# Turning a chunk's keys, b and values by whole channel tiles in the RWKV recurrence

## The chip, the cores and the metric

One Trainium2 chip, one core of it (core 0). The metric is the device time of one execution of the whole program in microseconds (us), lower is better; the time of a kernel is the median of its runs. Three runs of the kernel before gave 4095.45, 4096.24 and 4096.84 us.

## The reference

The program computes two blocks one after the other on 512 tokens of 1024 channels, all in float32. The first is a Conformer-like block (a gated convolution branch, an RWKV-7 time mix, a gated MLP with a short convolution), behind 16 meta tokens; the second has two layers of three attention or gating branches and a mixture of 16 experts. The change lies in one place, the recurrence of the time mix:

```python
def rwkv7_recurrence(r, decay, k, v, a, b):
    """All (B, T, H, N) float32. State S (B, H, N_v, N_k):
    S_t = S_{t-1} diag(decay_t) + (S_{t-1} a_t) b_t^T + v_t k_t^T ;  y_t = S_t r_t."""
    def step(s, inp):
        r_t, w_t, k_t, v_t, a_t, b_t = inp
        sa = jnp.einsum("bhvk,bhk->bhv", s, a_t)
        s = s * w_t[:, :, None, :] + sa[..., None] * b_t[:, :, None, :] + v_t[..., None] * k_t[:, :, None, :]
        y = jnp.einsum("bhvk,bhk->bhv", s, r_t)
        return s, y
    ...
```

There are 16 heads of 64 channels, and 528 positions.

## The kernel before

The program is written for five engines directly: each has its own list of instructions, in the order of the Python code, and they meet at semaphores (`wk_...` in the recurrence). Nothing reorders them.

**Layout.** r, k, v, a and b lie channel-major: a tile of 128 channels, that is two heads of 64, on the 128 partitions, and the positions along the row (`TP` = 576 columns a tile, 8 tiles). The recurrence takes 64 positions at a time, a chunk, and there are 9 (`NCH`). Head `(i, p0)` is tile `i`, partitions `p0` to `p0 + 63`. Nearly every product works on one head, 64 rows by 64 columns of TensorE, so four of them use different quarters of the array; `per_head`, `add_per_head` and `scores` go through the 16 heads in that pattern (`quads`). For tiles 0 to 3 input and output stand on the same half of the partitions, for tiles 4 to 7 on the other half (`other`).

**One chunk.** With the products of a key or b column against the chunk's rows (`scores_b`, `scores_k`) come the masked score matrices; a triangular system is inverted in five doublings, each a product `join` and a product `joined`, with a step of VectorE behind each (`join_y`, L3650; `join_x`, L3655) and copies by ScalarE (`join_take`); GpSimd multiplies the next level's masks (`wk_al`). Beside that chain the chunk before is finished: `solved`, `outputs_from_state`, `outputs`, `state_next`. At the end `rows_from_values` and `rows_from_state` start this chunk's own right-hand side.

**The turns.** Three operands are needed position-major too: `turn_v`, `turn_b`, `turn_k` bring v, b and k of the chunk from (channel, position) to (position, channel) by a product with the identity, one for each head, so 16 products of 64x64x64 a turn. The results fill half of banks 4 and 5 of PSUM (v and k the first 256 columns of each, b the second), and ScalarE copies them to `W_VT`, `W_BT`, `W_KT` (`chunk_take`, L3272) and raises `wk_ve`, `wk_be`, `wk_ke`. The same two banks hold the scores (512 columns each) in between, which VectorE masks (`mask`, L3628). `rows_from_values`, `outputs` and `state_next` read the turned operands.

**Order on TensorE.** For chunk n, with c = n - 1:

```python
            join(n, 1); solved(c); joined(n, 1); outputs_from_state(c)
            join(n, 2); turn_v(n); joined(n, 2); outputs(c)
            join(n, 3); scores_k(n); joined(n, 3); state_next(c)
            join(n, 4); turn_b(n); joined(n, 4); turn_k(n)
            join(n, 5); scores_b(n + 1); joined(n, 5)
            rows_from_values(n); rows_from_state(n)
```

ScalarE takes, in this order: `W_U`, join 1, `W_VT`, joins 2 and 3, `W_BT`, the outputs, `W_KT`, joins 4 and 5, `W_W`. Behind the last chunk come the eight tiles of `g_up` (L3049, L3050) and then, on semaphore `wk_o` of the last chunk, the loads of conv_out's weights into the ring of buffers that the recurrence used for its own tiles.

Of the kernel before, what the change touches and what calls it, by code (L numbers as in the profile page):

```python
# [9 lines left out]
ACT = mybir.ActivationFunctionType  # L10
# [3 lines left out]
P = 128  # L14
D = 1024
KT = D // P
# [6 lines left out]
HD = 64  # L23
# [3 lines left out]
CH = 64  # L27
PADT = CH - N_META
TP = T1 + PADT
# [167 lines left out]
def build(nc, I, out):  # L197
# [3 lines left out]
    def S(name):  # L201
        if name not in sems:
            sems[name] = nc.alloc_semaphore(name)
        return sems[name]

    A = ctx.enter_context(nc.sbuf_tensor("arena", [P, 53200], F32))
    PS = ctx.enter_context(nc.psum_tensor("psum", [P, 8, BANK], F32))

    def sb(off, n, p0=0, p1=P):
        return A[p0:p1, off:off + n]  # L210
# [11 lines left out]
    R_, K_, V_ = CS + KT * T1, CS + KT * T1 + KT * TP, CS + KT * T1 + 2 * KT * TP  # L222
    A_, B_ = V_ + KT * TP, V_ + 2 * KT * TP
# [5 lines left out]
    ident, ones_d, ones_h, mean_h = (sb(o, P) for o in (IDN, OND, BON, BOM))  # L229
# [75 lines left out]
    for l in range(DEPTH2):  # L305
        q = everything if l < DEPTH2 - 1 else xs_only
# [364 lines left out]
    def at(off, n, p0=0, p1=P):  # L671
        return A[p0:p1, off:off + n] if isinstance(off, int) else A[p0:p1, ds(off, n)]
# [199 lines left out]
    def layer(l):  # L872
# [1665 lines left out]
    NH = KT * CH  # L2538
    W_MB, W_MK, W_BT, W_KT, W_VT, W_XT = ([RING + o + u * n for u in range(2)] for o, n in (
        (0, 2 * NH), (4 * NH, 2 * NH), (8 * NH, NH), (10 * NH, NH), (12 * NH, NH), (14 * NH, NH)))  # L2540
    W_X, W_Y, W_W, W_U, W_G = (TMP + n * NH for n in range(5))
# [6 lines left out]
    QH, QW = KT // 2, KT // 2 * CH  # L2548
    own = lambda i, p0: p0
    other = lambda i, p0: p0 if i < QH else HD - p0  # L2550
    quads = [(i, p0) for g in range(QH) for i in (g, QH + g) for p0 in (0, HD)]
    in_two = lambda off: sb(off, NH).rearrange("p (b t) -> p b t", b=2)
    two_by_head = lambda off: sb(off, NH).rearrange("p (b i t) -> p b i t", b=2, t=CH)
# [8 lines left out]
    def head_at(off, i, p0):  # L2562
        return A[p0:p0 + HD, off + i * CH:off + i * CH + CH]

    def score_at(off, i, p0, part):
        c = off + (2 * i + part) * CH
        return A[p0:p0 + HD, c:c + CH]

    def chunk_at(off, c, i, p0):
        t = off + i * TP + c * CH  # L2570
        return A[p0:p0 + HD, t:t + CH]

    UB, UW, FC, F_ = R_, T1 + FFN_K - 1, B_, K_
    HALF = FT // 2
# [224 lines left out]
    def _(pe):  # L2799
# [116 lines left out]
        pe.wait_ge(S("prep_done"), KT)  # L2916
        pe.wait_ge(S("wk_g"), 1)

        def per_head(bank, part, out, *terms):
            for g in range(QH):  # L2920
                for j, (lhs, rhs) in enumerate(terms):
                    for i in (g, QH + g):
                        for p0 in (0, HD):
                            q, c = out(i, p0), part * QW + g * CH
                            mm = pe.matmul(PS[q:q + HD, bank + i // QH, c:c + CH], lhs(i, p0), rhs(i, p0),  # L2925
                                           start=(j == 0), stop=(j == len(terms) - 1))
            return mm

        def add_per_head(first, *terms):
            for g in range(QH):  # L2930
                for j, (lhs, rhs) in enumerate(terms):
                    for i in (g, QH + g):
                        for p0 in (0, HD):
                            mm = pe.matmul(PS[p0:p0 + HD, 6 + i // QH, g * CH:g * CH + CH], lhs(i, p0), rhs(i, p0),
                                           start=(first and g == 0 and j == 0), stop=not first, skip_group_check=True)
            return mm

        def scores(n, off, done):
            for i, p0 in quads:
                c, t, q = i % QH * 2 * CH, i * TP + n * CH, other(i, p0)  # L2940
                rows_and_keys = A[p0:p0 + HD, R_:R_ + 2 * (A_ - R_)].rearrange("p (g t) -> p g t", g=2)[:, :, t:t + CH]
                mm = pe.matmul(PS[q:q + HD, 4 + i // QH, c:c + 2 * CH], chunk_at(off, n, i, p0), rows_and_keys,
                               start=True, stop=True)
            mm.then_inc(S(done), 1)

# [4 lines left out]
            scores(n, B_, "wk_sb")  # L2950

        def scores_k(n):
            pe.wait_ge(S("wk_ve"), n + 1)
            scores(n, K_, "wk_sk")

        def turn(n, off, part, done):
            per_head(4, part, other, (lambda i, p0: chunk_at(off, n, i, p0), lambda i, p0: ident[p0:p0 + HD, p0:p0 + HD]))\
                .then_inc(S(done), 1)

        def turn_v(n):  # L2960
            pe.wait_ge(S("wk_x0"), n + 1)
            pe.wait_ge(S("wk_al1"), n + 1)
            pe.wait_ge(S("wk_mb"), 2 * n + 2)
            turn(n, V_, 0, "wk_tv")

        def turn_b(n):
            pe.wait_ge(S("wk_mk"), 2 * n + 2)
            turn(n, B_, 1, "wk_tb")

        def turn_k(n):  # L2970
            pe.wait_ge(S("wk_be"), n + 1)
            turn(n, K_, 0, "wk_tk")

        def join(n, level):
            if level == 1:
# [19 lines left out]
        def rows_from_values(c):  # L2995
            z = c % 2
            pe.wait_ge(S("wk_mk"), 2 * c + 2)
            pe.wait_ge(S("wk_ve"), c + 1)
            if c:
                pe.wait_ge(S("wk_oe"), c)  # L3000
                pe.wait_ge(S("wk_ga"), c)
            add_per_head(True, (lambda i, p0: score_at(W_MK[z], i, other(i, p0), 1),
                                lambda i, p0: head_at(W_VT[z], i, other(i, p0)))).then_inc(S("wk_wv"), 1)

        def rows_from_state(c):
            pe.wait_ge(S("wk_g"), c + 1)
            pe.wait_ge(S("wk_wv"), c + 1)
            add_per_head(False, (lambda i, p0: chunk_at(A_, c, i, p0), lambda i, p0: head_at(W_G, i, p0)))\
                .then_inc(S("wk_w"), 1)

        def solved(c):
            pe.wait_ge(S("wk_we"), c + 1)
            pe.wait_ge(S("wk_xte"), JOINS * (c + 1))
            per_head(6, 1, other, (lambda i, p0: head_at(W_XT[c % 2], i, p0), lambda i, p0: head_at(W_W, i, p0)))\
                .then_inc(S("wk_u"), 1)

        def outputs_from_state(c):
            pe.wait_ge(S("wk_ue"), c + 1)
            add_per_head(True, (lambda i, p0: head_at(W_G, i, p0), lambda i, p0: chunk_at(R_, c, i, p0))).then_inc(S("wk_os"), 1)

        def outputs(c):
            z = c % 2
            pe.wait_ge(S("wk_os"), c + 1)
            add_per_head(False, (lambda i, p0: head_at(W_VT[z], i, other(i, p0)), lambda i, p0: score_at(W_MK[z], i, other(i, p0), 0)),
                         (lambda i, p0: head_at(W_U, i, other(i, p0)), lambda i, p0: score_at(W_MB[z], i, other(i, p0), 0)))\
                .then_inc(S("wk_o"), 1)

        def state_next(c):
            z = c % 2
            pe.wait_ge(S("wk_ke"), c + 1)  # L3030
            pe.wait_ge(S("wk_be"), c + 1)
            per_head(6, 1, own, (lambda i, p0: head_at(W_KT[z], i, other(i, p0)), lambda i, p0: head_at(W_VT[z], i, other(i, p0))),
                     (lambda i, p0: head_at(W_BT[z], i, other(i, p0)), lambda i, p0: head_at(W_U, i, other(i, p0))))\
                .then_inc(S("wk_gp"), 1)

        g_rhs = lambda k, c0, cn: at(LO + (k + 1) * LW + 1 + c0, cn, 0, (P, 32)[k])
# [17 lines left out]
        for n in range(NCH):  # L3054
            c, now = n - 1, n > 0
# [96 lines left out]
    def _(act):  # L3152
# [117 lines left out]
        def chunk_take(dst, bank, part, ready, n, done):  # L3270
            act.wait_ge(S(ready), n + 1)
            nc.scalar.activation(in_two(dst), made_at(bank, part), ACT.Copy).then_inc(S(done), 1)  # L3272

        def turned_over(n, src, done):
            for p0 in (0, HD):
                q = HD - p0
                ins = nc.scalar.activation(A[q:q + HD, W_XT[n % 2] + QW:W_XT[n % 2] + NH], src(p0), ACT.Copy)
            ins.then_inc(S(done), 1)
# [25 lines left out]
        for n in range(NCH):  # L3304
            c, now = n - 1, n > 0
            if now:
                chunk_take(W_U, 6, 1, "wk_u", c, "wk_ue")
            join_take(n, 1)
            chunk_take(W_VT[n % 2], 4, 0, "wk_tv", n, "wk_ve")
            join_take(n, 2)  # L3310
            join_take(n, 3)
            chunk_take(W_BT[n % 2], 4, 1, "wk_tb", n, "wk_be")
            if now:
                outputs_take(c, "wk_ga")
            chunk_take(W_KT[n % 2], 4, 0, "wk_tk", n, "wk_ke")
            join_take(n, 4)
            join_take(n, 5)
            chunk_take(W_W, 6, 0, "wk_w", n, "wk_we")
            if n + 1 < NCH:
                first_take(n + 1)  # L3320
# [568 lines left out]
```

## Time and profile before

| | |
|---|---|
| median of the runs shown | 4096.24 us (4095.45 to 4096.84) |
| the profiled execution: span, which the page gives as its time | 4097.9 us, 64251 instructions |
| TensorE busy | 93% of the span |
| weight loads (PEld) | 62% |
| VectorE, ScalarE, GpSimd busy | 40%, 26%, 20% |
| mean granted TensorE clock | 0.976 |
| HBM | 164 GB/s over the span |
| the recurrence, first to last row of L2925 | 554 to 758 us |

A row of the profile names the line of the program, the engine and what it does. MATMUL rows (PE) and LDWEIGHTS rows (PEld) are counted apart; a product in float32 can have several of each. "Idle before" is how long the engine had nothing to do ahead of the instruction, and what the profile sees as ending it; "issue" says that it sees nothing. L2925, L2934 and L2942 are the matmuls of `per_head`, `add_per_head` and `scores`, so they stand for many steps of the recurrence; the time tells which.

### The profile page before, as it was taken

To read this page: it belongs to the slowest core of one execution; us is meant where nothing else is said; L and a number is where in the kernel's file an instruction comes from. 1 tells how busy PE (TensorE), PEld (TensorE's weight loads), DVE (VectorE), ACT (ScalarE), POOL (GpSimd) and SP (SyncE) were. 2 spreads that over 40 slices of the span, in tenths; PEclk is the share of its full clock that TensorE was granted. 3 is DMA by queue.
4 is the path that set the end of the run, shared out by engine and by line. 5 is a ranking of instruction groups with operands and counts; after the bars stand their busy time and mean duration, and the time that the engine had idled before them with its cause. 6 is when DMAs were issued, how large, how long until landed. Compare 5 with 4: busy or idle time off the path is not lost. (4 is left out here: it accounts for less than half of the span.)

```text
span 4097.9 us, 64251 instructions
## 1 busy us (share of the span) xinstructions
PE 3820.2 (93%) x27686; PEld 2540.4 (62%) x27686; DVE 1645.2 (40%) x2714; ACT 1053.5 (26%) x2220; POOL 807.7 (20%) x657
## 2 busy tenths in 40 slices
PE   8999977899999899989999799999989999979888
PEld 6777766687888666655555444444766688723322
DVE  2585765455444434446334300000535554411112
ACT  2112544312111223334211321121314341211111
POOL 2100012033550121212233101100322144300000
PEclk9999999999999899999999899999999999989999
DMA  3584300232233122010112499998220112399997
GB/s 116 180 304 165 87 26 4 90 121 96 84 90 85 54 72 70 27 42 21 53 51 103 177 399 410 410 412 354 81 90 27 42 49 105 121 376 426 427 427 306
DMA packets 196790, 673.79 MB, mean 164 GB/s; under 512 B 12174, under 2 KB 78414, under 8 KB 171678
## 3 DMA queue, kind: packets, MB, share of 16 engines
q1 hardware_dynamic: 190782, 649.76, 41.5%
q0 software_dynamic: 5728, 19.93, 1.6%
q8 instruction: 221, 3.62, 0.4%
q14 instruction: 59, 0.48, 0.0%
HBM read 647.50 MB, written 25.98 MB: 164 GB/s over the span
## 5 line engine op out<-in xcount | busy, mean ns | idle before, releaser
L559 PE MATMUL psum<-arena 128*128 128x264 f32 (+2 forms) x7120 | 1784.6, 413 | 14.2 <-DVE arena L627 6.5
L559 PEld LDWEIGHTS psum<-arena 128*128 128x128 f32 x7120 | 1350.0, 190 | 442.5 <-issue 11.3
L594 ACT ACTIVATE arena<-psum 128x256 f32<-128x256 f32 (+2 forms) x405 | 169.8, 419 | 930.4 <-PE psum L559 875.0
L1484 PE MATMUL psum<-arena 128*64 128x512 f32 x1536 | 345.3, 601 | 42.1 <-DMA arena<-in_w_e 39.1
L458 POOL TENSOR_TENSOR arena<-arena 128x512 f32<-128x512 f32 (+1 forms) x114 | 164.8, 1446 | 1016.2 <-PE psum L559 965.6
L1489 PE MATMUL psum<-arena 128*32 128x512 f32 x3072 | 347.6, 593 | 0.9 <-ACT arena L1851 0.7
L2439 DVE TENSOR_TENSOR arena<-arena,psum 128x512 f32<-128x512 f32 x32 | 22.0, 688 | 739.2 <-PE psum L1499 484.6
L1484 PEld LDWEIGHTS psum<-arena 128*64 128x64 f32 x1536 | 109.5, 138 | 264.5 <-issue 226.2
L386 PE MATMUL psum<-arena 128*128 128x265 f32 (+2 forms) x1120 | 256.9, 389 | 3.3 <-ACT arena L3187 3.3
L386 PEld LDWEIGHTS psum<-arena 128*128 128x128 f32 (+1 forms) x1120 | 210.2, 189 | 44.9 <-ACT arena L3187 3.7
L1489 PEld LDWEIGHTS psum<-arena 128*32 128x32 f32 x3072 | 98.5, 110 | 188.5 <-issue 172.0
L1499 PE MATMUL psum<-arena 128*32 128x256 f32 x3072 | 183.4, 379 | 0.0
L448 POOL TENSOR_TENSOR arena<-arena 128x512 f32<-128x512 f32 (+1 forms) x114 | 142.4, 1249 | 206.2 <-DMA arena<-in_w_rwkv_out 73.8
L614 DVE TENSOR_TENSOR arena<-arena,psum 128x264 f32<-128x264 f32 (+2 forms) x98 | 45.3, 462 | 340.7 <-PE psum L559 340.7
L1499 PEld LDWEIGHTS psum<-arena 128*32 128x32 f32 x3072 | 100.3, 110 | 106.4 <-issue 57.3
L3537 DVE SCALAR_TENSOR_TENSOR arena<-arena 128x528 f32<-128x528 f32 x240 | 164.8, 759 | 0.0
L627 DVE TENSOR_TENSOR arena<-arena,psum 128x256 f32<-128x256 f32 (+1 forms) x91 | 43.4, 483 | 266.6 <-PE psum L559 264.1
L450 POOL TENSOR_TENSOR arena<-arena 128x512 f32<-128x512 f32 (+1 forms) x114 | 141.8, 1244 | 9.0
L2925 PE MATMUL psum<-arena 64*64 64x64 f32 x4544 | 99.9, 230 | 43.7 <-issue 29.1
L451 POOL TENSOR_TENSOR arena<-arena 128x512 f32<-128x512 f32 (+1 forms) x114 | 140.3, 1231 | 0.0
L2462 DVE SCALAR_TENSOR_TENSOR arena<-psum,arena 128x512 f32<-128x512 f32 (+1 forms) x96 | 67.2, 706 | 181.8 <-PE psum L1448 165.9
L607 DVE TENSOR_TENSOR arena<-arena,psum 128x264 f32<-128x264 f32 (+2 forms) x98 | 45.1, 461 | 188.5 <-PE psum L559 167.2
(420 smaller groups left out, 4088.9 us busy)
## 6 DMA issues: line engine op xcount, KB each, us to landing
arena<-in_w_e SPq DMA_DIRECT2D x192, 2048.0 KB, 15.2
arena<-in_w_in SPq DMA_DIRECT2D x38, 2048.0 KB, 8.1
arena<-in_w_ada SPq DMA_DIRECT2D x24, 2048.0 KB, 11.7
arena<-in_ffn_up SPq DMA_DIRECT2D x22, 1024.0 KB, 7.6
arena<-in_w_branch SPq DMA_DIRECT2D x6, 2048.0 KB, 7.7
arena<-in_ffn_down SPq DMA_DIRECT2D x8, 1408.0 KB, 8.2
arena<-in_w_in SPq DMA_DIRECT2D x16, 512.0 KB, 4.4
arena<-in_w_out SPq DMA_DIRECT2D x4, 2048.0 KB, 7.8
```

What stands on the lines that cost most here:

```text
L386: mm = pe.matmul(PS[0:m, 2 * region + c, 0:cn], w[0:kp, k, j * P:j * P + m], rhs(k, c0, cn), start=(k == 0), stop=(k == s.kt - 1))
L448: tt(s1, block(1, 0), block(1, 1), ALU.add).then_inc(S("sv_sum"), 1)
L450: tt(s2, s1, block(0, 0), ALU.subtract).then_inc(S("sv_sum"), 1)
L451: tt(block(1, 0), block(0, 0), block(1, 0), ALU.subtract).then_inc(S("sv_sum"), 1)
L458: tt(a12, a12, sums(p)[1], ALU.subtract).then_inc(S("sv_sum"), 1)
L559: mm = pe.matmul(PS[:, bank, 0:cn], loaded, moved, start=fresh and k == 0, stop=k == h - 1, skip_group_check=not fresh)
L594: nc.scalar.activation(dst, PS[:, c if made == M5 else a, 0:cn], ACT.Copy, scale=scale).then_inc(S("sv_cp"), 1)
L1484: mm = pe.matmul(PS[c * HD:c * HD + HD, b + (m > 0), :], x(kk), w[:, k, c * BW:c * BW + BW], start=(kk == 0), stop=(kk == KT - 1))
L1489: pe.matmul(PS[r:r + 32, b + (m > 0), :], x(kk)[:, a:a + 32], w[:, k, c * BW:c * BW + BW], start=(kk == 0), stop=(kk == KT - 1))
L1499: mm = pe.matmul(PS[c * 32:c * 32 + 32, b + 2, (m > 0) * CTX:(m > 0) * CTX + CTX], xc(kk), cut, start=(kk == 0), stop=(kk == KT - 1))
L2925: mm = pe.matmul(PS[q:q + HD, bank + i // QH, c:c + CH], lhs(i, p0), rhs(i, p0), start=(j == 0), stop=(j == len(terms) - 1))
L3537: nc.vector.scalar_tensor_tensor(out=at(ck(k), T1), in0=at(j + ak(k), T1), scalar=pc("conv_w", n), in1=at(ck(k), T1), op0=ALU.mult, op1=AL ...
```

## The change

A turn takes whole tiles of 128 channels in place of single heads. For g = 0 to 3 the 128 channels of tile g are transposed to partitions 0 to 63 of one bank, and those of tile 4 + g multiplied by the 128x128 identity to partitions 64 to 127 of the same bank: 8 instructions of the program, each with 128 rows, 64 columns and 128 moving, in place of 16. v and k go to bank 4, b to bank 5, each a whole bank, copied by the new `turn_take`. In the turned operand head (i, p0) then stands elsewhere than before, so `turned_at` finds it, and `natural` gives for each place of the pattern the head that it now works on: `scores`, `add_per_head`, `solved` and `state_next` go by it. The waits follow the banks: `turn_v` needs only the mask of bank 4, `scores_k` waits for both, `turn_k` no longer waits for `wk_be`.

```diff
+    natural = lambda i, p0: i if p0 == 0 else (i + QH) % KT
...
+    def turned_at(off, i, p0):
+        q, c = other(i, p0), off + i % QH * P + p0
+        return A[q:q + HD, c:c + CH]
...
-        def per_head(bank, part, out, *terms):
+        def per_head(bank, part, out, *terms, tile=lambda i, p0: i):
...
-                            mm = pe.matmul(PS[q:q + HD, bank + i // QH, c:c + CH], lhs(i, p0), rhs(i, p0),
+                            mm = pe.matmul(PS[q:q + HD, bank + tile(i, p0) // QH, c:c + CH], lhs(i, p0), rhs(i, p0),
...
         def scores_k(n):
+            pe.wait_ge(S("wk_mb"), 2 * n + 2)
             pe.wait_ge(S("wk_ve"), n + 1)
             scores(n, K_, "wk_sk")
 
-        def turn(n, off, part, done):
-            per_head(4, part, other, (lambda i, p0: chunk_at(off, n, i, p0), lambda i, p0: ident[p0:p0 + HD, p0:p0 + HD]))\
-                .then_inc(S(done), 1)
+        def turn(n, off, bank, done):
+            for g in range(QH):
+                pe.transpose(PS[0:HD, bank, g * P:g * P + P], at(off + g * TP + n * CH, CH), ident)
+                mm = pe.matmul(PS[HD:P, bank, g * P:g * P + P], at(off + (QH + g) * TP + n * CH, CH), ident,
+                               start=True, stop=True)
+            mm.then_inc(S(done), 1)
 
         def turn_v(n):
             pe.wait_ge(S("wk_x0"), n + 1)
             pe.wait_ge(S("wk_al1"), n + 1)
-            pe.wait_ge(S("wk_mb"), 2 * n + 2)
-            turn(n, V_, 0, "wk_tv")
+            pe.wait_ge(S("wk_mb"), 2 * n + 1)
+            turn(n, V_, 4, "wk_tv")
 
         def turn_b(n):
             pe.wait_ge(S("wk_mk"), 2 * n + 2)
-            turn(n, B_, 1, "wk_tb")
+            turn(n, B_, 5, "wk_tb")
 
         def turn_k(n):
-            pe.wait_ge(S("wk_be"), n + 1)
-            turn(n, K_, 0, "wk_tk")
+            turn(n, K_, 4, "wk_tk")
...
+        def turn_take(dst, bank, ready, n, done):
+            act.wait_ge(S(ready), n + 1)
+            nc.scalar.activation(sb(dst, NH), PS[:, bank, :], ACT.Copy).then_inc(S(done), 1)
...
-            chunk_take(W_VT[n % 2], 4, 0, "wk_tv", n, "wk_ve")
+            turn_take(W_VT[n % 2], 4, "wk_tv", n, "wk_ve")
...
-            chunk_take(W_BT[n % 2], 4, 1, "wk_tb", n, "wk_be")
+            turn_take(W_BT[n % 2], 5, "wk_tb", n, "wk_be")
...
-            chunk_take(W_KT[n % 2], 4, 0, "wk_tk", n, "wk_ke")
+            turn_take(W_KT[n % 2], 4, "wk_tk", n, "wk_ke")
```

On TensorE, from join 4 of a chunk to its join 5, the program before has these rows (a first product with its waits and 15 more; `turn_b` waits for `wk_mk`, `turn_k` for `wk_be`):

```order
L2925 MATMUL psum<-arena 64x64 [waits wk_ye,wk_al,wk_xe]
L2925 MATMUL psum<-arena 64x64 x15
L2925 MATMUL psum<-arena 64x64 [waits wk_mk]
L2925 MATMUL psum<-arena 64x64 x15
L2925 MATMUL psum<-arena 64x64 [waits wk_xte,wk_ye]
L2925 MATMUL psum<-arena 64x64 x15
L2925 MATMUL psum<-arena 64x64 [waits wk_be]
L2925 MATMUL psum<-arena 64x64 x15
```

Both turns become four pairs of a transpose (L2964) and a product (L2965) with 128 columns of output; the order of the groups stays.

In the changed program the end of that stretch, `turn_b`'s last pairs, joined 4 (L2930 is now the line of `per_head`) and the start of `turn_k`, reads:

```order
L2964 MATMUL psum<-arena 64x128
L2965 MATMUL psum<-arena 64x128
L2930 MATMUL psum<-arena 64x64 [waits wk_xte,wk_ye]
L2930 MATMUL psum<-arena 64x64 x15
L2964 MATMUL psum<-arena 64x128
L2965 MATMUL psum<-arena 64x128
```

`turn_k`'s first instruction now waits for nothing of its own.

At `turn_v` and `scores_k` of the first chunk, on TensorE too, the program before has:

```order
L2925 MATMUL psum<-arena 64x64 [waits wk_mb,wk_al1,wk_x0]
L2925 MATMUL psum<-arena 64x64 x15
L2925 MATMUL psum<-arena 64x64 [waits wk_xte,wk_ye]
L2925 MATMUL psum<-arena 64x64 x15
L2925 MATMUL psum<-arena 64x64 [waits wk_ye,wk_al,wk_xe]
L2925 MATMUL psum<-arena 64x64 x15
L2942 MATMUL psum<-arena 64x128 [waits wk_ve]
```

and the changed one, from the last pair of `turn_v`:

```order
L2965 MATMUL psum<-arena 64x128
L2930 MATMUL psum<-arena 64x64 [waits wk_xte,wk_ye]
L2930 MATMUL psum<-arena 64x64 x15
L2930 MATMUL psum<-arena 64x64 [waits wk_ye,wk_al,wk_xe]
L2930 MATMUL psum<-arena 64x64 x15
L2947 MATMUL psum<-arena 64x128 [waits wk_ve,wk_mb]
```

`scores_k` has a second semaphore there. The lists of VectorE, GpSimd and SyncE are the same instructions in the same order; on ScalarE the three copies keep their places.

## Rows read from the trace of the kernel before

**Rows 1.** The page: engines, and one line of its costliest groups

```profile
PE 3820.2 (93%) x27686; PEld 2540.4 (62%) x27686; DVE 1645.2 (40%) x2714; ACT 1053.5 (26%) x2220; POOL 807.7 (20%) x657
...
L2925 PE MATMUL psum<-arena 64*64 64x64 f32 x4544 | 99.9, 230 | 43.7 <-issue 29.1
```

**Rows 2.** Waits of TensorE, 577.43 to 746.72 us: total, times, longest

```profile
PE psum L2925 <- issue: 27.7, 31, 1.8
PE psum L2934 <- issue: 8.6, 11, 1.3
PE psum L2925 <- DVE arena L3650: 4.9, 15, 0.4
...
PE psum L2942 <- issue: 2.5, 3, 0.9
```

**Rows 3.** Timeline of TensorE, 623.4 to 639.2 us: start, length, count, idle before

```profile
623.50 0.82 PE L2925 MATMUL psum<-arena 64*64 64x64 f32 x35 [0.58 <-issue]
...
625.13 1.10 PE L2934 MATMUL psum<-arena 64*64 64x64 f32 x60
627.45 0.33 PE L2934 MATMUL psum<-arena 64*64 64x64 f32 x4 [1.23 <-issue]
...
631.32 1.74 PE L2925 MATMUL psum<-arena 64*64 64x64 f32 x102 [1.10 <-issue]
633.38 0.62 PE L2925 MATMUL psum<-arena 64*64 64x64 f32 x25 [0.33 <-DVE arena L3650]
635.22 0.81 PE L2925 MATMUL psum<-arena 64*64 64x64 f32 x39 [1.22 <-issue]
636.39 0.69 PE L2925 MATMUL psum<-arena 64*64 64x64 f32 x32 [0.36 <-DVE arena L3655]
```

**Rows 4.** Busy time by stretch, from gap to gap: PE and PEld with their counts

```profile
627.45:631.32 3.87, 2.77 (x127) 2.46 (x128) 2.62 (x4) 0.66 (x2) 1.28 (x1) 1.00 0.02 4
631.32:635.22 3.90, 2.35 (x128) 2.13 (x127) 1.28 (x2) 1.68 (x4) 1.06 (x1) 1.00 0.01 4
```

**Rows 5.** DMA queues, 577.43 to 746.72 us: packets, MB, share

```profile
q8 instruction: 44, 0.72, 1.7%
```

**Rows 6.** DMA, 623.50 to 627.45 us in 40 slices: what they moved

```profile
GB/s 0 0 0 0 0 0 0 0 0 0 0 0 0 0 0 0 0 166 0 0 0 0 0 0 0 0 0 0 0 0 0 0 0 0 0 0 0 0 0 0
```

**Rows 7.** DMA queues, 954 to 1380 us

```profile
q8 instruction: 16, 0.26, 0.3%
```

**Rows 8.** L2808, transposes at the start of the program: its instructions, and its timeline

```profile
L2808 PE MATMUL psum<-arena x32: 421/421/474, 11.6 to 21.1; 128*128 128x128 f32 x32
...
11.63 1.09 PE L2808 MATMUL psum<-arena 128*128 128x128 f32 x4 [11.63 <-DMA arena<-in_x]
```

**Rows 9.** Timeline of TensorE at L1228 and L1243, at the full clock

```profile
1636.72 1.09 PE L1228 MATMUL psum<-arena 128*128 128x128 f32 x8
1637.74 1.09 PE L1243 MATMUL psum<-arena 128*64 128x128 f32 x16
```

**Rows 10.** Timeline of TensorE behind the recurrence, tile shapes alternating

```profile
756.23 0.71 PE L3049 MATMUL psum<-arena 128*128 128x264 f32 x2
756.87 0.71 PE L3050 MATMUL psum<-arena 32*128 32x264 f32 x2
757.51 0.69 PE L2925 MATMUL psum<-arena 64*64 64x64 f32 x32
758.13 0.49 PE L3049 MATMUL psum<-arena 128*128 128x264 f32 x1
```

**Rows 11.** Timeline, one tile shape of the same width, 32 records

```profile
778.48 7.39 PE L386 MATMUL psum<-arena 128*128 128x264 f32 x32
```

**Rows 12.** Timeline of ScalarE at the copy of the turned b

```profile
633.11 0.60 ACT L3272 ACTIVATE arena<-psum 128x512 f32<-128x512 f32 x1 [1.29 <-PE psum L2925]
```

**Rows 13.** Busy time by stretch at the recurrence's start; PEclk is third from the end

```profile
550.00:570.00 20.00, 14.57 (x416) 13.12 (x416) 9.81 (x16) 5.45 (x13) 5.22 (x5) 0.50 0.02 6
```

**Rows 14.** Timeline of TensorE in chunk 0

```profile
557.87 3.08 PE L2925 MATMUL psum<-arena 64*64 64x64 f32 x96 [0.84 <-DVE arena L3655]
```

More of the change, by code:

```diff
@@ L2933, in add_per_head @@
                         for p0 in (0, HD):
-                            mm = pe.matmul(PS[p0:p0 + HD, 6 + i // QH, g * CH:g * CH + CH], lhs(i, p0), rhs(i, p0),
+                            mm = pe.matmul(PS[p0:p0 + HD, 6 + natural(i, p0) // QH, g * CH:g * CH + CH], lhs(i, p0), rhs(i, p0),
                                            start=(first and g == 0 and j == 0), stop=not first, skip_group_check=True)
@@ L2939, in scores @@
             for i, p0 in quads:
-                c, t, q = i % QH * 2 * CH, i * TP + n * CH, other(i, p0)
+                c, t, q = i % QH * 2 * CH, natural(i, p0) * TP + n * CH, other(i, p0)
                 rows_and_keys = A[p0:p0 + HD, R_:R_ + 2 * (A_ - R_)].rearrange("p (g t) -> p g t", g=2)[:, :, t:t + CH]
-                mm = pe.matmul(PS[q:q + HD, 4 + i // QH, c:c + 2 * CH], chunk_at(off, n, i, p0), rows_and_keys,
+                mm = pe.matmul(PS[q:q + HD, 4 + i // QH, c:c + 2 * CH], chunk_at(off, n, natural(i, p0), p0), rows_and_keys,
                                start=True, stop=True)
@@ L3002, in rows_from_values @@
             add_per_head(True, (lambda i, p0: score_at(W_MK[z], i, other(i, p0), 1),
-                                lambda i, p0: head_at(W_VT[z], i, other(i, p0)))).then_inc(S("wk_wv"), 1)
+                                lambda i, p0: turned_at(W_VT[z], i, p0))).then_inc(S("wk_wv"), 1)
         def rows_from_state(c):
@@ L3007, in rows_from_state @@
             pe.wait_ge(S("wk_wv"), c + 1)
-            add_per_head(False, (lambda i, p0: chunk_at(A_, c, i, p0), lambda i, p0: head_at(W_G, i, p0)))\
+            add_per_head(False, (lambda i, p0: chunk_at(A_, c, natural(i, p0), p0), lambda i, p0: head_at(W_G, natural(i, p0), p0)))\
                 .then_inc(S("wk_w"), 1)
@@ L3013, in solved @@
             pe.wait_ge(S("wk_xte"), JOINS * (c + 1))
-            per_head(6, 1, other, (lambda i, p0: head_at(W_XT[c % 2], i, p0), lambda i, p0: head_at(W_W, i, p0)))\
+            per_head(6, 1, other, (lambda i, p0: head_at(W_XT[c % 2], i, p0), lambda i, p0: head_at(W_W, natural(i, p0), p0)))\
                 .then_inc(S("wk_u"), 1)
@@ L3018, in outputs_from_state @@
             pe.wait_ge(S("wk_ue"), c + 1)
-            add_per_head(True, (lambda i, p0: head_at(W_G, i, p0), lambda i, p0: chunk_at(R_, c, i, p0))).then_inc(S("wk_os"), 1)
+            add_per_head(True, (lambda i, p0: head_at(W_G, natural(i, p0), p0),
+                                lambda i, p0: chunk_at(R_, c, natural(i, p0), p0))).then_inc(S("wk_os"), 1)
         def outputs(c):
@@ L3023, in outputs @@
             pe.wait_ge(S("wk_os"), c + 1)
-            add_per_head(False, (lambda i, p0: head_at(W_VT[z], i, other(i, p0)), lambda i, p0: score_at(W_MK[z], i, other(i, p0), 0)),
+            add_per_head(False, (lambda i, p0: turned_at(W_VT[z], i, p0), lambda i, p0: score_at(W_MK[z], i, other(i, p0), 0)),
                          (lambda i, p0: head_at(W_U, i, other(i, p0)), lambda i, p0: score_at(W_MB[z], i, other(i, p0), 0)))\
@@ L3031, in state_next @@
             pe.wait_ge(S("wk_be"), c + 1)
-            per_head(6, 1, own, (lambda i, p0: head_at(W_KT[z], i, other(i, p0)), lambda i, p0: head_at(W_VT[z], i, other(i, p0))),
-                     (lambda i, p0: head_at(W_BT[z], i, other(i, p0)), lambda i, p0: head_at(W_U, i, other(i, p0))))\
+            per_head(6, 1, own, (lambda i, p0: turned_at(W_KT[z], i, p0), lambda i, p0: turned_at(W_VT[z], i, p0)),
+                     (lambda i, p0: turned_at(W_BT[z], i, p0), lambda i, p0: head_at(W_U, i, other(i, p0))), tile=natural)\
                 .then_inc(S("wk_gp"), 1)
```

## The prediction

> **What bounds the kernel now.** The change lies in the recurrence, 554 to 763 us of a span of 4097.9 us; the rest is untouched. So I read that stretch alone. TensorE is 93% busy over the span, and L2925, the line of `per_head` through which the turns run too, has 43.7 us of idle time ahead of it, 29.1 us of that put down to "issue": nothing in the profile holds the engine back [rows 1]. Restricted to 577.43 to 746.72 us (chunks 1 to 8, without the ends), the view of waits gives 27.7 + 8.6 + 2.5 = 38.8 us of "issue" over the three lines of products, and only 4.9 us for the largest wait on another engine, VectorE's first step of a join, L3650 [rows 2]. The reader is to see that the known partners of the recurrence are not what TensorE waits for.
>
> The timeline of TensorE shows where those gaps stand: at 623.50, 627.45, 631.32 and 635.22 us, in the middle of groups (the 64 records of one group are cut into 60 and 4) [rows 3]. Between two gaps lie 127 or 128 MATMUL and as many LDWEIGHTS rows, whatever they compute, and 3.87 or 3.90 us, whatever is waited for in them; TensorE is busy in 2.77 and 2.35 us of it [rows 4]. That is a count of instructions, about 256. The DMA queue of kind "instruction" moved 44 packets, 0.72 MB, in the 169.29 us, one per 3.85 us [rows 5]; in one such piece the only packet lies in the 18th of 40 slices, 1.7 us after the gap before, with 2 us to the next [rows 6]. In a stretch of 426 us with wide products there are 16 [rows 7]. So each packet is a block of instructions, asked for when the block before is entered, and TensorE uses it up sooner than the next comes. **The recurrence is bound by instruction supply: 3.85 us / 256 = 15.0 ns per instruction**, and the joins' waits hide inside.
>
> **The change part by part.** *Instructions removed.* A product of `per_head` issues two passes, each a load and a multiply: the 4544 MATMUL rows of L2925 [rows 1] are 2272 products. A transpose issues one: L2808 has 32 MATMUL rows for its 32 transposes [rows 8], and every MATMUL has one LDWEIGHTS [rows 1]. A turn was 16 products, 64 instructions; it is 4 transposes and 4 products, 8 + 16 = 24. Over 27 turns that is 1080 fewer, less nine, since `scores_k` gains a second semaphore and so, as I count the other waits for two, one instruction per chunk. Chunks 1 to 8: 8 x 119 x 15.0 ns = **-14.3 us**.
>
> *The turn gets longer on TensorE.* A group of 32 narrow records takes 0.69 us, of which the last 0.22 overlaps what follows, 0.47 us of the engine [rows 3]. For the wide turn the nearest row is L1243 (128 rows by 64 columns, 128 moving, halves alternating): 16 records in 1.09 us, as long as 8 of full width at L1228, so the two halves run side by side [rows 9]. The turn has one record in the lower half and two in the upper per step, so the upper's 8 set it: 1.09 us, 0.82 without the last record's tail. Going from 64x64 to another tile shape costs too: 32 narrow records at 757.51 are followed by a wide one at 758.13, 0.62 instead of 0.47 us; two alternating shapes at L3049 and L3050 take 0.64 us per pair [rows 10] where the same width without alternating takes 0.22 us per record, 0.45 [rows 11]. So 0.15 us in and 0.20 out: 0.15 + 0.82 + 0.20 = 1.17 us, **0.70 us more per turn**. From below, a turn costs nothing more if supply hides all of it; from above, see the first rival.
>
> *Does supply still hide it?* The tightest place is join(4), turn_b, joined(4), turn_k, join(5): 64 + 24 + 64 + 24 + 64 = 240 instructions, some 245 with waits, 3.68 us of supply. TensorE needs 3 x 0.47 + 2 x 1.17 = 3.75 us. About even. What is late next is ScalarE's copy of the turned keys, 0.60 us [rows 12]: turn_k's last record now ends some 0.7 us later, and `scores_b` of the next chunk waits for `wk_ke`, which is given 1.44 + 0.27 + 0.05 + 0.60 = 2.36 us after joined(4) begins (the copy starts 0.05 us after the record's end, 633.06 to 633.11 [rows 3, 12]), against 0.47 + 1.17 + 0.47 = 2.11 us for TensorE; behind it on ScalarE stands the copy of join 4 (1.2 us), which joined(5) waits for. That is 0.25 to 0.3 us per chunk, when this run of instructions falls in one block; I take half: 8 x 0.15 = **+1.2 us**. Elsewhere a turn stands beside groups of 64 and 128 instructions and stays inside 3.85 us.
>
> *Chunk 0.* Its clock is 0.50, the lower level of 1.2 GHz, until 570 us [rows 13]; there TensorE runs without "issue" gaps, 96 records in 3.08 us [rows 14]: fewer instructions bring nothing. A narrow group is 0.96 us there (3.08 / 96 x 32, less the tail), and eight steps of a wide turn at the 0.23 us of L2808 at the start of the program, four transposes in 1.09 us [rows 8], are 1.7 us, 2.2 with both shape changes. So 1.25 us more for each of the first two turns; the third, pushed past 570 us, costs 0.70: **+3.2 us**.
>
> *Edits that cost nothing.* `turn_v` waits for one mask instead of two, and `scores_k` for the second: both masks were needed already by join(2) through GpSimd's product, ahead of both on the queue. `turn_k` drops its wait for `wk_be`: the copy that gives it ends at 633.71, before joined(4) is through [rows 3, 12]. The copies read one bank of 512 columns instead of two of 256, the same elements. The other products keep their shapes, only their banks and columns change. DMA: conv_out's weights are loaded on `wk_o` of the last chunk, so what follows shifts whole.
>
> Sum: -14.3 + 1.2 + 3.2 = **-9.9 us**. The profiled execution's span of 4097.9 is 1.7 us above the median of the runs shown, 4096.24; I take the difference off the median: **4086 us**.
>
> **The rivals.** (1) *The halves do not run side by side when one transposes.* L1243 has two ordinary products; no row shows a transpose beside one. Then 12 steps of 0.109 us in place of 8, 0.4 us more per turn. The tight place becomes 4.6 us against 3.7: 8 x 0.8 = 6.4 us given back, and 1 us in chunk 0: 4093 us. For: nothing here pairs them. Against: they differ in column half as L1243's do.
>
> (2) *The gaps are not instruction supply.* Then no gap closes, and TensorE is on the path: before the group behind a turn it idles 0.33 to 0.36 us for VectorE [rows 3], and 0.70 us is added. From 0.34 us on a longer turn decides: 24 x (0.70 - 0.34) + 3.2 = +11.8 us, 4108 us, slower. Against: 44 packets beside 45 gaps [rows 2, 5], even in instructions. The Trainium skill's page "Runtime: NRT & Kernel Launch", section "Instruction fetch mechanics", says that crossing a 16 KiB boundary is "mostly hidden" and that dispatch is slower than the refill; by that rule this rival's time would hold. This trace disagrees: 38.8 us of gaps at those boundaries [rows 2].
>
> (3) *The change does not remove what it says*: transposes into half the columns issue two passes like products. Then 8 instructions more per turn, 27 x 8 x 15.0 ns = 3.2 us: 4089 us. Against: all 32 rows of L2808 are single.
>
> **How the numbers follow.** The forecast has 0.70, rival 1 0.18, rival 2 0.07, rival 3 0.05. The forecast's own ends are 4080 (all 1071 instructions count, 16.1 us, and no turn costs anything) and 4089. Range: 4079.5, the gain's end less half the spread of the runs, to 4093, rival 1; left out are rival 2 and the tails of the others. A measurement here can tell 0.2%, 8.2 us, from no change. Within the forecast some 0.06 lies short of that bound: faster 0.64; same 0.06 + 0.18 + 0.05 = 0.29; slower 0.07.
>
> **What would show it.** Right: between 577 us and the recurrence's end about four instruction packets fewer, still some 3.85 us apart and each with a gap of "issue"; a turn of 12 MATMUL rows within about 1.1 us; the recurrence about 10 us shorter and all later stages unchanged. Wrong: packets as many as before, or spaced well over 3.85 us with "issue" gone and VectorE or ScalarE named as the wait (the turns took over the path); a turn of 16 rows (rival 3) or of 1.5 us (rival 1).

## The result, and the profile after

The changed kernel takes **4112.11 us** (median of 9 runs, 4105.63 to 4130.64), the kernel before beside it on the same chip 4096.84 us (9 runs, 4093.38 to 4102.37). The ratio is 1.0038, 95% interval 1.0023 to 1.0052: it is **15 us slower**. The forecast was 4086 us, in a range that ended at 4093.

The page after, with its span, engines and the queue that carries instructions:

```profile
span 4124.0 us, 63180 instructions
...
PE 3882.6 (94%) x27146; PEld 2562.8 (62%) x27146; DVE 1644.2 (40%) x2714; ACT 1052.4 (26%) x2220; POOL 808.1 (20%) x657
...
q8 instruction: 217, 3.56, 0.4%
```

The same queue before:

```profile
q8 instruction: 221, 3.62, 0.4%
```

Before there were 64251 instructions, so 1071 are gone, with 27686 - 27146 = 540 MATMUL rows [rows 1] and four packets. The instructions went as counted; TensorE is nevertheless busy for 62 us more, a part of it at a lower clock, as shown below. The groups of TensorE's instructions in the recurrence, 546 to 775 us, say where (busy us, mean ns, then the idle time ahead):

```profile
L2930 PE MATMUL psum<-arena 64*64 64x64 f32 x3669 | 84.6, 235 | 18.1 <-issue 9.4 <-DVE arena L3668 2.5 <-DVE arena L3652 2.1
L2965 PE MATMUL psum<-arena 128*64 128x128 f32 x216 | 53.0, 332 | 0.0
...
L2964 PE MATMUL psum<-arena 128*64 128x128 f32 x108 | 35.1, 325 | 1.2 <-issue 1.2
```

108 rows for 27 x 4 transposes: each issues one pass. But the turns cost 53.0 + 35.1 = 88.1 us of busy time, 3.3 us each over both clocks, in place of 27 groups of 32 narrow records. The view of waits of TensorE, 577.43 to 746 us, shows what happened to "issue":

```profile
PE psum L2930 <- issue: 8.3, 14, 1.5
PE psum L2930 <- ACT arena L3281: 1.3, 6, 0.2
...
PE psum L2964 <- issue: 1.2, 1, 1.2
PE psum L2947 <- issue: 0.3, 1, 0.3
```

9.8 us of "issue" where there were 38.8 us [rows 2], and no other engine in its place: VectorE's steps have left the list down to 0.2 us, ScalarE's `chunk_take` (L3281, the copies of `W_U` and `W_W`) stands at 1.3, and the new `turn_take` (L3285) isn't among them. TensorE waits less because it has more to do. The timeline of TensorE gives one turn (`turn_b`, at the full clock), from start to start:

```profile
665.79 0.30 PE L2964 MATMUL psum<-arena 128*64 128x128 f32 x1
666.02 0.43 PE L2965 MATMUL psum<-arena 128*64 128x128 f32 x2
666.39 0.30 PE L2964 MATMUL psum<-arena 128*64 128x128 f32 x1
...
667.80 0.43 PE L2965 MATMUL psum<-arena 128*64 128x128 f32 x2
668.16 0.69 PE L2930 MATMUL psum<-arena 64*64 64x64 f32 x32
668.79 0.30 PE L2964 MATMUL psum<-arena 128*64 128x128 f32 x1
```

The turn takes 668.16 - 665.79 = **2.37 us**, 0.59 us for each of its four pairs. The forecast's 1.17 us includes 0.15 us on the way in, which lie ahead of the turn's first start; like for like it had 0.82 + 0.20 = 1.02. The way in came as forecast: the narrow group ahead of the next turn takes 668.79 - 668.16 = 0.63 us in place of 0.47. Each record starts 0.07 us before the one ahead of it ends (0.30 long, the next after 0.23; 0.43 long for two, the next after 0.36 or 0.37), whereas a record of 128 columns among its own kind follows after 0.11 us. By these rows, in which a product's end is modelled, the engine all but empties between a transpose and a product, seven times in a turn.

There is a second loss. Busy time by stretch (length; PE, PEld, VectorE, ScalarE, GpSimd with counts; the granted clock third from the end):

```profile
545.20:579.30 34.10, 27.90 (x472) 19.77 (x476) 12.41 (x20) 7.29 (x18) 5.21 (x5) 0.50 0.01 4
590.00:640.80 50.80, 46.33 (x1525) 35.62 (x1525) 26.39 (x40) 20.85 (x49) 14.91 (x14) 1.00 0.02 4
640.80:651.00 10.20, 10.20 (x165) 7.00 (x168) 2.35 (x4) 2.90 (x7) 0.00 (x0) 0.50 0.01 2
651.00:712.50 61.50, 55.37 (x1873) 43.00 (x1866) 30.75 (x48) 26.66 (x63) 17.80 (x17) 1.00 0.02 4
712.50:722.70 10.20, 10.20 (x124) 6.42 (x128) 1.93 (x3) 2.72 (x6) 1.06 (x1) 0.50 0.01 2
```

In this execution the clock falls to 0.50, the level of 1.2 GHz, twice inside the recurrence, for 10.2 us each time, after stretches in which TensorE was 91% (46.33 of 50.80) and 90% busy; and at the start it stays there until 579.3 us instead of 570 [rows 13]. The first step of VectorE on a chunk's scores marks the chunks; its nine rows (first and last start behind the durations) before, and after:

```profile
L3636 DVE COPY_PREDICATED arena<-arena,psum x9: 726/740/742, 552.0 to 728.2; 128x512 f32<-128x512 uint32 x9
```

```profile
L3649 DVE COPY_PREDICATED arena<-arena,psum x9: 727/739/745, 548.1 to 745.2; 128x512 f32<-128x512 uint32 x9
```

Eight chunks take 197.1 us instead of 176.2. Of the 20.9 us more, chunk 0 has 10.0 (30.26 to 20.26, by single rows), and the two chunks with the falls of the clock last 25.96 and 27.63 us beside 21.6 to 24.1 of the other five.

### The profile page after: what moved, and what is told of

Read it like the earlier page. It is cut to its first block and busy times, and to the rows that moved or that the text cites. A ratio compares the mean times of both kernels' runs of the same rounds, so it can differ in the third digit from the quotient of the medians.

```text
span 4124.0 us, 63180 instructions
## 1 busy us (share of the span) xinstructions
PE 3882.6 (94%) x27146; PEld 2562.8 (62%) x27146; DVE 1644.2 (40%) x2714; ACT 1052.4 (26%) x2220; POOL 808.1 (20%) x657
## 5 line engine op out<-in xcount | busy, mean ns | idle before, releaser
L2883 PE MATMUL psum<-arena 128*128 128x264 f32 x512 | 117.4, 387 | 0.0
```

The lines of the kernel that those rows point to most:

```text
L2883: mm = pe.matmul(PS[:, 6 + c, 0:C1], at(gate_w[g % 3] + k * P, P), rhs_h(k, c * C1, C1), start=(k == 0), stop=(k == KT - 1))
```

## The experiments

Theory A came from that turn: every step between a transpose and an ordinary product empties TensorE, so the turns are too long for the supply of instructions to hide them. Theory B, its rival: what costs is the new shape or place (128 rows by 64 columns, banks, the two halves), not the kind. A third question was whether the supply, on which the forecast rested, is the bound at all, and a fourth (C) whether transposes make the clock fall.

**e1: products in place of the transposes.** The change stays, but the lower half is turned by ordinary products, so that there is no step between kinds, at 8 instructions more per turn.

```diff
-                pe.transpose(PS[0:HD, bank, g * P:g * P + P], at(off + g * TP + n * CH, CH), ident)
+                pe.matmul(PS[0:HD, bank, g * P:g * P + P], at(off + g * TP + n * CH, CH), ident,
+                          start=True, stop=True)
```

> The changed kernel with its four transposes a turn replaced by four ordinary products with the identity (eight products, two passes each, halves alternating). Theory A (every step between a transpose and an ordinary product drains TensorE, 0.59 us a pair and 2.37 us a turn in the changed kernel; supply of instructions still binds): a turn takes 1.0 to 1.2 us at the full clock, the instructions are 864 fewer than before instead of 1,071 fewer, and the time is 4 to 9 us below the kernel before. Rival B (the drain is that of the 128x64 tile shape, or the new layout and its waits, whatever the kind of product): a turn stays over 2 us and the time stays within 4 us of the changed kernel, some 15 us above the kernel before. Theory C on the clock (the granted clock falls in the recurrence because transposes take the place of products): no stretch at 0.50 between 590 us and the end of the recurrence; its rival: the stretches at 0.50 stay.

Measured: 4088.64 us (11 runs) beside 4095.16 for the kernel before, ratio 0.9985 (0.9976 to 0.9994): 6.5 us faster than before, 2.5 to 9.8 by the interval. Timeline of TensorE in e1, one turn:

```profile
668.69 0.32 PE L2964 MATMUL psum<-arena 128*64 128x128 f32 x1
668.70 0.32 PE L2966 MATMUL psum<-arena 128*64 128x128 f32 x1
668.85 0.27 PE L2964 MATMUL psum<-arena 128*64 128x128 f32 x1
...
669.51 0.27 PE L2966 MATMUL psum<-arena 128*64 128x128 f32 x1
669.72 0.69 PE L2930 MATMUL psum<-arena 64*64 64x64 f32 x32
```

The two halves run side by side (starts 0.01 us apart) and the turn takes 1.02 us with 16 records, against 2.37 with 12. That is what the forecast had for the wide turn without its way in, 1.02 us, so the shape is innocent. With the turn this short, "issue" is again most of what TensorE waits for; waits of TensorE in e1, 560 to 735 us, and the row that marks its chunks:

```profile
PE psum L2930 <- issue: 18.0, 24, 1.6
PE psum L2939 <- issue: 4.1, 8, 1.1
PE psum L2947 <- issue: 1.7, 2, 0.9
```

```profile
L3650 DVE COPY_PREDICATED arena<-arena,psum x9: 725/740/743, 549.5 to 714.8; 128x512 f32<-128x512 uint32 x9
```

A chunk behind chunk 0 lasts 20.93 us on average, 22.27 before: 1.34 us less for 95 instructions fewer (three turns of 32, less the new wait), where 15.0 ns each give 1.43.

On the clock theory C expected no stretch at 0.50 between 590 us and the end of the recurrence. There is one of 3 us, without a transpose in the turns and after 67.5 us in which TensorE was 81% busy (54.85 of 67.50); another follows behind the recurrence, from 760 to 766 us.

```profile
590.00:657.50 67.50, 54.85 (x2194) 48.16 (x2192) 36.36 (x56) 31.98 (x74) 21.42 (x21) 1.00 0.02 4
657.70:660.70 3.00, 3.00 (x70) 2.88 (x68) 0.65 (x2) 1.14 (x3) 0.36 (x1) 0.50 0.00 0
```

**e2: the transposes grouped.** Four transposes, then four products: one step between kinds inside a turn in place of seven, the instructions as in the change.

```diff
             for g in range(QH):
                 pe.transpose(PS[0:HD, bank, g * P:g * P + P], at(off + g * TP + n * CH, CH), ident)
+            for g in range(QH):
                 mm = pe.matmul(PS[HD:P, bank, g * P:g * P + P], at(off + (QH + g) * TP + n * CH, CH), ident,
```

> The changed kernel with the four transposes of a turn first and then its four products: the same instructions, one step between kinds inside a turn instead of seven. Theory A (drain at each step between kinds): a turn takes 4 x 0.11 + 0.2 + 8 x 0.11 + 0.35 = 1.7 to 1.9 us at the full clock instead of 2.4, and the time lies 5 to 12 us below the changed kernel. Rival B (tile shape or layout): a turn stays at 2.4 us and the time at the changed kernel's. On the clock: if transposes as such let it fall, the stretches at 0.50 in the recurrence stay as in the changed kernel; if the idle drains do, they get fewer.

Measured: 4089.80 us (11 runs), ratio 0.9991 (0.9982 to 1.0) to the kernel before beside it, 5.4 us below where the changed kernel was 15 above. These 20 us are more than the 5 to 12 expected of the grouping. Its turn, in the timeline of TensorE:

```profile
670.38 0.63 PE L2964 MATMUL psum<-arena 128*64 128x128 f32 x4
670.94 1.09 PE L2966 MATMUL psum<-arena 128*64 128x128 f32 x8
671.96 0.78 PE L2930 MATMUL psum<-arena 64*64 64x64 f32 x32
```

1.58 us, shorter than the 1.7 to 1.9 expected. A chunk behind chunk 0 lasts 21.42 us on average, 0.85 less than before, though 119 instructions fewer would give 1.8: at this length the turn already gives back half. Of the clock, one stretch of some 3 us at 0.50 is left in the recurrence behind chunk 0, from 628 us on.

**e3: more instructions for the kernel before.** After `turn_k` 16 products of 64x64x64 write a part of PSUM that nobody reads: 64 instructions a chunk, 576 in all, and some 0.5 us of TensorE each time.

```diff
+            for i, p0 in quads:
+                q = other(i, p0)
+                pe.matmul(PS[q:q + HD, i // QH, QW:QW + CH], ident[p0:p0 + HD, p0:p0 + HD], ident[p0:p0 + HD, p0:p0 + HD],
+                          start=True, stop=True)
```

> The kernel before with 16 more 64x64x64 products a chunk, of the identity with itself into a part of two PSUM banks that nothing uses, between the third turn and the fifth join: 64 instructions a chunk, 576 in all, and 0.47 us of TensorE a chunk, in a place where it idles 0.36 us for VectorE. Supply theory (15.0 ns per instruction): 576 x 15.0 ns = 8.6 us slower, two instruction packets more, spaced 3.85 us as before. Rival (the recurrence is bound by the joins' waits, and the gaps named issue are something else): at most 9 x (0.47 - 0.36) = 1 us slower.

Measured: 4102.96 us (11 runs), ratio 1.0024 (1.0012 to 1.0035): 7.8 us more (4.9 to 14.3 by the interval), 13.5 ns per instruction (8.5 to 24.9). Waits of TensorE and the instruction queue, 577.43 to 751 us:

```profile
PE psum L2925 <- issue: 32.6, 35, 1.7
...
PE psum L2934 <- issue: 4.4, 4, 1.6
PE psum L2942 <- issue: 4.3, 4, 1.2
```

```profile
q8 instruction: 46, 0.75, 1.8%
```

46 packets in 173.6 us are one per 3.77 us, close to the 3.85 of before [rows 5], and the idle time has not shrunk for all the added work. The rival's 1 us lies outside the interval: the bound of the recurrence before was the supply of instructions.

**e5: two of a kind.** The order product, transpose, transpose, product, twice: four steps between kinds inside a turn.

```diff
+            for g in range(0, QH, 2):
+                upper(g)
+                lower(g)
+                lower(g + 1)
+                mm = upper(g + 1)
```

> The changed kernel with its eight instructions a turn in the order product, transpose, transpose, product, twice: the same instructions, four steps between kinds inside a turn instead of seven (the grouped order had one, eight ordinary products none). Theory A (each step between kinds drains TensorE): the turn's length goes with the number of steps: 2.37 us at seven, 1.57 us at one and 1.09 us without transposes were measured, so 1.9 to 2.1 us at the full clock, and a time between the grouped order and the changed kernel, 4094 to 4106 us. Rival (what helps in the grouped order is only that transposes don't stand directly behind products of the other half): a turn as short as the grouped order's, 1.6 us. On the clock: stretches at 0.50 between 590 us and the end of the recurrence in number or length between those of the grouped order (one of 3.4 us) and of the changed kernel (two of 10.2 us).

Measured: 4098.61 us (12 runs) beside 4093.77, ratio 1.001 (1.0001 to 1.002), between e2 and the change. Timeline of TensorE in e5, one turn of 1.99 us:

```profile
667.63 0.43 PE L2967 MATMUL psum<-arena 128*64 128x128 f32 x2
668.00 0.41 PE L2964 MATMUL psum<-arena 128*64 128x128 f32 x2
668.33 0.65 PE L2967 MATMUL psum<-arena 128*64 128x128 f32 x4
668.91 0.41 PE L2964 MATMUL psum<-arena 128*64 128x128 f32 x2
669.25 0.43 PE L2967 MATMUL psum<-arena 128*64 128x128 f32 x2
669.62 0.70 PE L2930 MATMUL psum<-arena 64*64 64x64 f32 x32
```

What it was to show of the clock came out otherwise: the same 108 transposes, and no stretch at 0.50 in the recurrence after chunk 0, with TensorE 90% busy (161.3 of the 180 us from 590 to 770 us).

**e6: transposes in the old shape.** The kernel before, with its narrow turns; the 8 products of a turn that write the lower half become 64x64 transposes. Same banks, layout and tiles as before, 16 instructions fewer per turn.

```diff
+                mm = pe.transpose(o, x, e) if q == 0 else pe.matmul(o, x, e, start=True, stop=True)
```

> The kernel before, layout, tile shapes and waits untouched, with the 8 of a turn's 16 single-head products that write the lower half of the partitions turned into transposes of the same 64x64: 48 instructions a turn instead of 64, eight steps between kinds. Theory A (steps between kinds drain, in any tile shape, by the length of the record before less 0.07 us): 8 x (0.218 - 0.07) = 1.2 us for the steps, a turn of 1.4 to 1.8 us instead of 0.69 us. Rival B (the drain belongs to the 128x64 shape or the new layout): a turn of 0.5 to 0.7 us, and 432 instructions fewer x 15.0 ns = 6.5 us off the time.

Measured: 4114.32 us (6 runs), ratio 1.0052 (1.0036 to 1.0068), with 432 instructions fewer. Its turn in the timeline of TensorE:

```profile
661.16 0.69 PE L2925 MATMUL psum<-arena 64*64 64x64 f32 x32
661.91 1.99 PE L2960 MATMUL psum<-arena 64*64 64x64 f32 x24
663.84 0.69 PE L2925 MATMUL psum<-arena 64*64 64x64 f32 x32
```

24 records in 1.99 us beside 32 in 0.69, more than theory A's 1.4 to 1.8. Theory B falls: nothing but the kind of instruction and its passes differ, and the turn grows here too. The row that marks its chunks:

```profile
L3639 DVE COPY_PREDICATED arena<-arena,psum x9: 724/742/750, 551.9 to 734.3; 128x512 f32<-128x512 uint32 x9
```

The time says less than the turn. The profiled execution's span, 4109.4 us, is 11.5 above that of before, but eight chunks take only 182.4 us instead of 176.2; 5.3 us more lie behind the last mark, where the clock is at 0.50 from 751 to 764 us. What of the time is the turns and what the clock is not shown.

**e7: the changed kernel once more**, for the part of the clock.

> The changed kernel once more, on the chip of the two others, for a second profile: whether its stretches at 0.50 between 590 us and the recurrence's end, and the long one at its start, come back. If they belong to the kernel: two or more of some 10 us, at whatever places, and a time 10 to 20 us above the kernel before. If they were chance: none, and a time near the sum of the turns alone, within 6 us of the kernel before.

Measured: 4114.84 us (6 runs), ratio 1.0054 (1.0035 to 1.0072). The profiled execution has a span of 4106.8 us, 17 us less than the one above. Busy time by stretch in it, chunk 0 and the rest of the recurrence; and the row that marks its chunks:

```profile
548.20:565.20 17.00, 12.43 (x250) 9.14 (x242) 6.96 (x11) 3.71 (x9) 5.20 (x5) 0.50 0.01 2
565.20:770.00 204.80, 184.70 (x5704) 137.78 (x5702) 93.52 (x142) 86.03 (x200) 50.22 (x48) 1.00 0.03 7
```

```profile
L3649 DVE COPY_PREDICATED arena<-arena,psum x9: 724/737/746, 549.1 to 736.8; 128x512 f32<-128x512 uint32 x9
```

No fall of the clock behind chunk 0 in the recurrence, as expected if the falls were chance, but 8.9 us more of span than before, where that case had up to 6. Its eight chunks take 11.5 us more than before (5.0 in chunk 0, 6.5 behind it); 2.9 us less ahead of the first mark, where no turn has run yet, and 0.3 more behind the last leave the 8.9. So some 11 us go with the turns themselves, and the further 17 us of the other execution go with the clock (chunk 0 5.0 us longer, the seven chunks behind it 4.5, and 8.7 behind the last mark, where the clock is at 0.50 from 784 to 801 us, less 1.0 for an earlier first mark). At 4108.65 us it is the second shortest of its six runs, so this says nothing of how the median's excess divides.

## Why the prediction was wrong

- **The bound before: held.** e3 adds 576 instructions and 7.8 us, with packets still 3.77 us apart; e1 takes 95 a chunk away and 1.34 us. 15.0 ns per instruction lies within e3's interval. The Trainium skill's page "Runtime: NRT & Kernel Launch", section "Instruction fetch mechanics", calls the cost of a boundary "mostly hidden"; these runs disagree, with 13.5 ns per added instruction (e3).
- **Instructions removed: counted right.** 1071 in all, and 217 packets in the program instead of 221. Rival 3 falls with the 108 rows of L2964.
- **"The turn gets longer on TensorE": the step that failed.** The forecast took eight steps at the pace of two ordinary products side by side [rows 9], 1.02 us without the way in; the turn takes 2.37. It had priced a change of tile shape on the way in and out, from rows 10 and 11, and none between a transpose and a product of the same shape. No row of before pairs these; this was said, and rival 1 was built on it, but its 0.4 us was a price for missing overlap alone, and 1.35 us were missing. The nearest row for an empty engine stood in the forecast's own group: alternating shapes cost 0.20 us per pair of records there [rows 10, 11], two steps of 0.10. Seven such steps would have added 0.7 us to the turn.
- What the runs put in its place: the turn's length at the full clock rises with the steps between kinds inside it, 1.02 us at none (e1), 1.58 at one (e2), 1.99 at four (e5), 2.37 at seven (the change); from one step to seven that is (2.37 - 1.58) / 6 = 0.13 us each. From none to one the overlap of the two halves goes as well. By estimate that divides the missing 1.35 us: twelve records of 0.11 us one after the other in place of eight take 0.44 longer, which is rival 1's price, and seven steps of 0.13 are 0.91, for which nothing in the forecast stood. e6 shows the same with the old tiles. The Trainium skill's page "TensorEngine Tiling (Array Packing)", section "Key Properties", says that changing the tiling mode drains TensorE; here it empties as well while the tile stays 128 by 64, or 64 by 64 in e6.
- **"Does supply still hide it?": fell with that size.** At the tight place TensorE needs 3 x 0.47 + 2 x (0.16 + 2.37) = 6.47 us against 3.68 of supply, where the forecast had 3.75. The same sum, with the ways in of 0.15 us in e1 and e5 and 0.24 in e2, gives 3.75 for e1 against 256 x 15.0 ns = 3.84, 5.05 for e2 and 5.69 for e5, both against 3.68: the times go in the order of these sums, though e1 and e2 are too close to be told apart. In a whole chunk of e7 behind chunk 0 (23.2 us on average, 90% busy: 20.9) TensorE works 5.2 us more than before (22.27 us at 119.69 of 169.29, the row below: 15.7). 4.2 us of that came out of idle time, the remaining 0.9 make the chunk longer, 7 x 0.93 = 6.5 us in all, where the removed instructions were to make each shorter by 1.8. TensorE's work took over from the supply at most places; the packets of the first profile are 168.6 / 38 = 4.44 us apart between 577.43 and 746 us, the prediction's own sign of being wrong, but with no other engine named. ScalarE's key copy, the wait that was to be late next (+1.2 us), never came into play as a price of its own: no product idled for `turn_take` there, and its three copies a chunk held up weight loads for 1.0 us in all (L2947, five times).

Busy time of before, same stretch as rows 2:

```profile
577.43:746.72 169.29, 119.69 (x5569) 106.22 (x5568) 84.27 (x128) 74.84 (x173) 48.56 (x46) 1.00 0.03 8
```

- **Chunk 0: too small.** 3.2 us forecast; 5.0 in e7 (25.24 less 20.26), although the low clock ended at 565 us there, and 10.0 in the first profile, where the clock stays at 0.50 until 579.3 us. A turn at that clock takes 3.96 us from its first start to its last end instead of 2.2; the steps between kinds are in it here too.
- **Rival 2 gave the time, not the cause.** Its 4108 us is nearest to what was measured, but it rested on gaps that are no supply, and e3 refutes that. Rival 1 had the place, and a third of the size.
- **The clock was in no case of the prediction.** In some executions it falls inside the recurrence or longer at its start (the change, e6), in others of the same kernel not (e7). That it is the transposes, theory C, is not borne out: e2 and e5 have as many and hardly any falls, and e1 has one without any. It fell behind a stretch with TensorE 81% busy in e1 and held through 90% in e5 and e7. The end of the low stretch at the start differs as much, from some 558 us in e1 to 579 in the change, and the forecast had fixed it at 570. What decides it stays open. The two longest of the changed kernel's nine runs, 4125.76 and 4130.64 us, have the lowest mean clocks of the nine, 0.971 and 0.972; the others have 0.975 to 0.979.

## What to carry to other kernels

Where instruction supply is the bound, an instruction saved is worth its share of the packet's time only as long as the engine's own work stays below it: compare the two at the tightest place, and price every change of kind between neighbours, not only of shape. A transpose between ordinary products saves instructions, but here it gave up the overlap of the halves and cost 0.13 us for each step between the kinds; use one kind for the whole group (as e1 does, faster than the kernel before and the change), or put all of one kind together. When no row shows two kinds side by side, the upper bound for that pair is that they run one after the other to the end.

## What the runs showed of the hardware

- A transpose and an ordinary product in float32 don't overlap on TensorE even in different column halves of the same tile shape: 0.59 us for one transpose and one product of 128 columns, where two products side by side take 0.22 (two steps of 0.11, e1).
- One program, the changed kernel, had a span of 4124.0 us with stretches at a granted clock of 0.50 twice inside the recurrence and once just behind it, and of 4106.8 us in another execution (e7) with none inside behind chunk 0.
